# A mixture-of-experts decoder step: empty slots out of range in the DMA adds, index tables by pass, h2 rows stored once

## What was changed

Slots without a token get an index of 8,192 or more (`FAR`), out of range for the gather and, now, for the add too; the dump rows go. The add has an index of its own (`idx_a`), which picks an accumulator by pass (`ACCS`), so that h2 is stored once in HBM and not twice. The tables of own expert and of valid slots are made by pass, by eight more small matmuls against `sel_ranks`. Three fills with zeros and the fill of the dump rows go. The copy of the transposed activation moves from VectorE to ScalarE (`act_turn`).

```diff
-ACC2 = 1024
-DUMP = 2 * ACC2
+NACC = 2
+FAR = 8192
...
+def make_accumulators():
+    used = [-1] * NACC
+    chosen = []
+    for u, tiles in enumerate(UNITS):
+        ranks = list(dict.fromkeys(t[0] for t in tiles))
+        free = sorted(range(NACC), key=lambda a: used[a])[:len(ranks)]
+        for a in free:
+            used[a] = u
+        chosen.append(dict(zip(ranks, free)))
...
 def moe_sync(sp):
-            sp.wait_ge(s("st_h2"), 32 * NT)
+            sp.wait_ge(s("st_h2"), 16 * NT)
...
 def pool_gather(pool, u):
-                                    bounds_check=ACC2 + TT - 1, oob_is_err=False).then_inc(s(f"gathered{u % XBUF}"), 16)
+                                    bounds_check=TT - 1, oob_is_err=False).then_inc(s(f"gathered{u % XBUF}"), 16)
...
 def pool_scatter(pool, u):
-            pool.indirect_dma_start(sum_dram, bass.IndirectOffsetOnAxis(idx[:, u % IDX:u % IDX + 1].bitcast(U32), axis=0),
-                                    ys[u % 2], None, bounds_check=DUMP + P - 1, compute_op=ALU.add
+            pool.indirect_dma_start(sum_dram, bass.IndirectOffsetOnAxis(idx_a[:, u % IDX:u % IDX + 1].bitcast(U32), axis=0),
+                                    ys[u % 2], None, bounds_check=NACC * TT - 1, oob_is_err=False, compute_op=ALU.add
                                     ).then_inc(s("scattered"), 16)
...
+        def act_turn(act, u):
+            act.wait_ge(s("pe_at"), NT + u + 1)
+            if u >= 2:
+                act.wait_ge(s("pe_down"), NT + u - 1)
+            nc.scalar.copy(actT[u % 2], bank[3][:, 0:256].rearrange("p (k t) -> p k t", k=2)).then_inc(s("d_at"), 1)
...
 def dve_unit(dve, u):
-            dve.wait_ge(s("pe_at"), NT + u + 1)
-            if u >= 2:
-                dve.wait_ge(s("pe_down"), NT + u - 1)
-            nc.vector.tensor_copy(actT[u % 2], bank[3][:, 0:256].rearrange("p (k t) -> p k t", k=2)).then_inc(s("d_at"), 1)
...
 def dve_meta(dve, u):
-            v.scalar_tensor_tensor(idx[:, b:b + 1], w[:, NE:NE + 1].bitcast(I32), keep_id[:, c:c + 1],
-                                   else_id[:, c:c + 1], ALU.bitwise_and, ALU.bitwise_or)
+            v.scalar_tensor_tensor(idx[:, b:b + 1], w[:, NE:NE + 1], valid[:, u:u + 1], else_x[:, u:u + 1], ALU.mult, ALU.add)
+            v.scalar_tensor_tensor(idx_a[:, b:b + 1], w[:, NE:NE + 1], valid[:, u:u + 1], else_a[:, u:u + 1], ALU.mult, ALU.add)
...
 def sort():
+                for a_, table in enumerate((emat, count_mat)):
+                    for q in range(4):
+                        t = mmul(bank[7][32 * q:32 * q + 32, 64 * a_:64 * a_ + NU], table[:, 0:32],
+                                 rank_mat[:, NE + NU * q:NE + NU * q + NU], True, True)
...
-            gap = ACC2 - TT
-            for rows_, n_ in ((h2_dram[TT:ACC2, :], 4), (sum_dram[TT:ACC2, :], 4), (sum_dram[ACC2 + TT:DUMP, :], 4)):
-                sp.dma_start(rows_.rearrange("r w -> (r w)").rearrange("(p a z) -> p a z", p=P, a=n_),
-                             bc(zeros[:, 0:gap * D // P // n_].unsqueeze(1), [P, n_, gap * D // P // n_])).then_inc(s("st_zero"), 16)
...
-                if n_ == 0:
-                    sp.dma_start(sum_dram[DUMP:DUMP + P, :], acc[:, i, :]).then_inc(s("st_x"), 16)
                 sp.wait_ge(s("d_h2"), n_ + 1)
-                for first in (0, ACC2):
-                    sp.dma_start(h2_dram[first + P * i:first + P * i + r_, :], h2row[0:r_, i, :]).then_inc(s("st_h2"), 16)
+                sp.dma_start(h2_dram[P * i:P * i + r_, :], h2row[0:r_, i, :]).then_inc(s("st_h2"), 16)
```

More of the change, by code:

```diff
@@ L108 @@
 IDX = 8
-def unit_column(u):
-    r, _, width, first = UNITS[u][0]
-    return (r if first == 0 else HEAVY + r) if width == 128 else HEAVY + SUPER + (r - HEAVY) // 2
+def make_accumulators():
[7 more added lines that the diff above has]
+        chosen.append(dict(zip(ranks, free)))
+    name = {a: n for n, a in enumerate(sorted(range(NACC), key=lambda a: -used[a]))}
+    return [{r: name[a] for r, a in c.items()} for c in chosen]
+ACCS = make_accumulators()
 def lists_landed(u):
@@ L194, in kernel_program @@
         h2T = at(45760, KD * TT).rearrange("p (k t) -> p k t", k=KD)
[L195 to L199, removed]
+        FIN_AT = (SLOT_AT[4], SLOT_AT[5])
+        fin = [at(a, NT * D).rearrange("p (t d) -> p t d", t=NT) for a in FIN_AT]
+        gain_f = at(47872, D)
+        fin_sq = [at(SLOT_AT[4] + NT * D, D), at(SLOT_AT[5] + NT * D, D)]
+        NSEL = NE + 4 * NU
+        rank_mat, count_mat = arena[0:NE, 384:384 + NSEL], arena[0:NE, 64:192]
+        sel_ranks = arena[0:NE, 704:704 + NSEL]
         key_row, key_col, rank_col = arena[0:NE, 192:256], arena[0:NE, 256:257], arena[0:NE, 258:259]
@@ L243, in kernel_program @@
         order_f, order_i, cnt_s = cosf[:, 0:64], cosf[:, 64:128].bitcast(I32), cosf[:, 128:192]
-        pair_e, pair_cnt = cosf[:, 192:208], cosf[:, 208:224]
-        NCOL = HEAVY + SUPER + HEAVY // 2
-        valid = cosf[:, 224:224 + NCOL]
+        own_e, valid = cosf[:, 192:192 + NU], cosf[:, 192 + NU:192 + 2 * NU]
+        unit_row, unit_acc = mask_m[:, 0:NU], mask_m[:, 64:64 + NU]
+        gate_cmp = bbf[:, 448:512]
         xs0f = xs0[:].rearrange("p a g n -> p (a g n)")
[L248 to L252, removed]
+        else_x, else_a = xs0f[:, 0:NU], xs0f[:, 64:64 + NU]
+        gate, idx, idx_a = xs0f[:, 128:128 + IDX], xs0f[:, 136:136 + IDX].bitcast(I32), xs0f[:, 144:144 + IDX].bitcast(I32)
+        gate_o, idx_o, idx_ao = xs0f[:, 152:153], xs0f[:, 153:154].bitcast(I32), xs0f[:, 154:155].bitcast(I32)
+        n_more_i = xs0f[0:1, 156:157].bitcast(I32)
         lists = [prmf[:, 66 * b:66 * b + GW] for b in range(META)]
@@ L260, in kernel_program @@
         pair_je, pair_rem, pair_ok = at(JT + 688, JP), at(JT + 712, JP), at(JT + 736, JP)
-        job_keep, job_else = at(JT + 760, JP).bitcast(I32), at(JT + 784, JP).bitcast(I32)
-        h2_dram = nc.dram_tensor("h2_rows", [ACC2 + TT, D], F32, kind="Internal").ap()
+        job_else, job_else_a = at(JT + 760, JP), at(JT + 784, JP)
+        h2_dram = nc.dram_tensor("h2_rows", [TT, D], F32, kind="Internal").ap()
         tab = nc.dram_tensor("expert_lists", [TAB, GW], F32, kind="Internal").ap()
         tab_list = tab[0:NE * CAP, :].rearrange("(e c) w -> e c w", e=NE)
-        sum_dram = nc.dram_tensor("sum_rows", [DUMP + P, D], F32, kind="Internal").ap()
+        sum_dram = nc.dram_tensor("sum_rows", [NACC * TT, D], F32, kind="Internal").ap()
         qkv_dram = nc.dram_tensor("qkv_samples", [3, NS, 512], F32, kind="Internal").ap()
@@ L373, in moe_sync @@
             sync_weights(sp, 2)
-            sp.wait_ge(s("st_x"), 16 * (NT + 1))
+            sp.wait_ge(s("st_x"), 16 * NT)
             sp.wait_ge(s("d_h2"), NT)
@@ L384, in moe_sync @@
                     for b in range(4):
[L385 removed]
+                        sp.dma_start(sum_dram[TT + SEQ:2 * TT, 256 * b:256 * b + 256],
                                      sh_samp[32 * b:32 * b + NS, :]).then_inc(s("st_sh"), 16)
                 else:
[L388 removed]
+                    sp.dma_start(sum_dram[TT + P * i:TT + P * i + P, :], sh_out[n_]
                                  ).then_inc(s("st_sh01" if n_ < 2 else "st_sh"), 16)
@@ L399, in moe_sync @@
                 r_ = rows_of(n_)
-                for buf, first in ((fin_a, 0), (fin_b, ACC2)):
-                    sp.dma_start(buf[n_][0:r_, :], sum_dram[first + P * i:first + P * i + r_, :]).then_inc(s(f"ld_tok{i}"), 16)
+                for a in range(2):
+                    sp.dma_start(fin[a][0:r_, n_, :], sum_dram[TT * a + P * i:TT * a + P * i + r_, :]
+                                 ).then_inc(s(f"ld_tok{i}"), 16)
             for n_, i in enumerate(LATE):
@@ L404, in moe_sync @@
                 if i == TE:
-                    sp.dma_start(outs["y_sample"][:, 0, :], fin_a[n_][0:NS, :]).then_inc(s("st_out"), 16)
+                    sp.dma_start(outs["y_sample"][:, 0, :], fin[0][0:NS, n_, :]).then_inc(s("st_out"), 16)
                 else:
-                    sp.dma_start(outs["y_prompt"][0, P * i:P * (i + 1), :], fin_a[n_]).then_inc(s("st_out"), 16)
+                    sp.dma_start(outs["y_prompt"][0, P * i:P * (i + 1), :], fin[0][:, n_, :]).then_inc(s("st_out"), 16)
             sp.wait_ge(s("st_out"), 16 * (5 + NT))
@@ L461, in moe_pool @@
                                             ).then_inc(s("st_tab"), 16)
-            pool.wait_ge(s("st_h2"), 32 * NT)
+            pool.wait_ge(s("st_h2"), 16 * NT)
             pool.wait_ge(s("d_zero"), 3)
@@ L465, in moe_pool @@
                 pool_gather(pool, u)
-            pool.wait_ge(s("st_x"), 16 * (NT + 1))
+            pool.wait_ge(s("st_x"), 16 * NT)
             pool.wait_ge(s("st_sh01"), 32)
@@ L484, in pool_more @@
         def pool_more(pool, k):
-            settle(pool, "ov_dve", 4 * k + 2, 3 * k)
+            settle(pool, "ov_dve", 3 * k + 2, 3 * k)
             pool.indirect_dma_start(xg[0], None, h2_dram, bass.IndirectOffsetOnAxis(idx_o.bitcast(U32), axis=0),
[L487 to L490, removed]
```

(90 more changed lines are left out.)

6 lines of the change are left out of this document (3 added, 3 removed).

## The computation

```python
def moe(h, w_router, router_bias, w_gate_e, w_up_e, w_down_e, w_gate_sh, w_up_sh, w_down_sh):
    ...
    _, eidx = lax.top_k(jnp.where(emask, sel, -jnp.inf), TOP_K)
    w = jnp.take_along_axis(scores, eidx, axis=1)
    w = w / jnp.sum(w, axis=-1, keepdims=True) * ROUTED_SCALE
    gates = jnp.einsum('tk,tke->te', w, jax.nn.one_hot(eidx, N_EXPERTS, dtype=jnp.float32)).astype(h.dtype)
    hg = jnp.einsum('td,edf->tef', h, w_gate_e)
    hu = jnp.einsum('td,edf->tef', h, w_up_e)
    act = jax.nn.silu(hg) * hu * gates[..., None]
    routed = jnp.einsum('tef,efd->td', act, w_down_e)
    shared = (jax.nn.silu(h @ w_gate_sh) * (h @ w_up_sh)) @ w_down_sh
    return routed + shared
# the layer: h2 = rmsnorm(x, norm2); y = rmsnorm(x + moe(h2), final_norm)
```

## Baseline

| | before |
|---|---|
| median of 3 runs | 1157.16 us (1156.03 to 1158.11) |
| the profiled execution: time, span | 1158.64 us, 1156.8 us |
| granted TensorE clock, mean | 0.941 |
| PE busy | 1013.1 us (88%) |
| VectorE (DVE), ScalarE (ACT), GpSimd (POOL) busy | 435.0, 200.5, 261.6 us |
| DMA | 308.98 MB, mean 267 GB/s |
| software queue (q0) over the span | 16,256 packets, 45.40 MB, 16.2% of 16 engines |

### Its profile

The page is one execution under the profiler, slowest core; times in us unless marked ns, Lnnn a source line. Parts: engine busy times, 40 slices in busy tenths (PEclk is TensorE's granted clock), DMA queues, the critical chain, the costliest instruction groups (busy, mean ns, idle before and its releaser), DMA issues.

```text
span 1156.8 us, 11769 instructions
## 1 busy us (share of the span) xinstructions
PE 1013.1 (88%) x3825; PEld 504.2 (44%) x3825; DVE 435.0 (38%) x1036; ACT 200.5 (17%) x401; POOL 261.6 (23%) x320
## 2 busy tenths in 40 slices
PE   5989987979888977899999979988999969997950
PEld 3564555556445533344444434433444424443420
DVE  6866467766936541223121212212122112221214
ACT  5150032312222211111111101111111101111112
POOL 2900056030300661021212112112021202222110
PEclk9989998989988988899999989999899979998995
DMA  9932020221353259699999999999999999999846
GB/s 330 407 148 74 1 73 1 91 67 74 109 206 126 74 227 415 258 356 367 380 368 380 367 386 383 366 381 380 373 375 349 377 379 353 340 371 369 293 87 225
DMA packets 72175, 308.98 MB, mean 267 GB/s; under 512 B 18529, under 2 KB 19585, under 8 KB 47153
## 3 DMA queue, kind: packets, MB, share of 16 engines
q1 hardware_dynamic: 48112, 261.07, 56.7%
q0 software_dynamic: 16256, 45.40, 16.2%
q10 hardware_dynamic: 7744, 1.73, 0.8%
HBM read 262.60 MB, written 55.79 MB: 275 GB/s over the span
## 4 chain that ended last, share of the span: by engine, by line
PE 68%; DMA 12%; DVE 8%; issue 6%; ACT 4%; POOL 2%; SPq 1%; POOLq 0%; DVEq 0%; ACTq 0%
PE bank L912 43%; PE bank L1839 20%; DMA sum_rows<-arena,xs 6%; PE bank L929 4%; DVE arena L1487 3%; DMA sum_rows<-arena 2%; POOL expert_lists L459 2%; DMA arena<-h_rows,xs 1%; PE bank L950 1%; DMA arena<-sum_rows 1%; ACT arena L1156 1%; ACT arena L1143 1%; DVE arena L1818 1%; DVE arena L1800 1%; DMA qkv_samples<-arena 1%
## 5 line engine op out<-in xcount | busy, mean ns | idle before, releaser
L912 PE MATMUL bank<-arena 128*128 128x512 f32 (+4 forms) x1890 | 630.2, 586 | 54.6 <-issue 34.2
L912 PEld LDWEIGHTS bank<-arena 128*128 128x128 f32 (+2 forms) x1890 | 249.2, 169 | 358.7 <-issue 343.6
L1839 PE MATMUL bank<-arena 128*128 128x512 f32 (+9 forms) x1208 | 308.3, 442 | 30.6 <-DVE arena L1487 8.3
L1839 PEld LDWEIGHTS bank<-arena 128*128 128x128 f32 (+4 forms) x1208 | 172.4, 191 | 160.0 <-issue 128.4
L449 POOL DMA_INDIRECT sum_rows<-arena,xs x52 | 81.7, 1571 | 497.8 <-DVE xs L667 301.0
L638 DVE SCALAR_TENSOR_TENSOR arena<-arena,xs,bank 128x256 f32<-128x256 f32 x52 | 34.7, 667 | 365.1 <-issue 326.6
L635 DVE COPY arena<-bank 128x512 f32<-128x512 f32 x52 | 36.0, 692 | 141.8 <-PE bank L912 130.8
L513 ACT ACTIVATE arena<-bank 128x256 f32<-128x256 f32 x52 | 20.0, 385 | 392.4 <-PE bank L912 287.3
L1487 DVE TENSOR_TENSOR arena<-arena 64x512 f32<-64x512 f32 (+8 forms) x79 | 69.6, 882 | 6.5 <-DMA arena<-o_samples 3.9
L440 POOL DMA_INDIRECT arena<-h_rows,xs x52 | 54.2, 1042 | 60.0 <-DVE xs L667 45.2
L929 PEld LDWEIGHTS bank<-ident,arena 128*128 128x128 f32 x416 | 47.3, 140 | 31.8 <-issue 28.0
(11 more groups left out here) (230 smaller groups left out, 513.4 us busy)
## 6 DMA issues: line engine op xcount, KB each, us to landing
arena<-in_w_gate_e SPq DMA_DIRECT2D x64, 1024.0 KB, 20.4
arena<-in_w_up_e SPq DMA_DIRECT2D x64, 1024.0 KB, 33.6
arena<-in_w_down_e SPq DMA_DIRECT2D x64, 1024.0 KB, 30.8
arena<-in_w_in SPq DMA_DIRECT2D x5, 2048.0 KB, 12.4
expert_lists<-arena SPq DMA_DIRECT2D x1, 8482.5 KB, 28.8
sum_rows<-arena SPq DMA_DIRECT2D x9, 512.0 KB, 26.2
arena<-in_x_prompt SPq DMA_DIRECT2D x8, 512.0 KB, 5.7
arena<-in_w_out SPq DMA_DIRECT2D x2, 2048.0 KB, 8.2
```

The lines of the kernel that those rows point to most:

```text
L912: return nc.tensor.matmul(o, l, r, start=start, stop=stop, skip_group_check=True)
L1839: return nc.tensor.matmul(o, l, r, start=start, stop=stop, skip_group_check=True, **kw)
```

## On the chip

The edit hardly moved the run time (-0.44%).

The changed kernel takes 1153.81 us (median of 12 runs, 1152.16 to 1156.80) beside 1158.22 us for the kernel before in the same runs: a ratio of 0.9956, 95% interval 0.9942 to 0.9971. Some 4 us came, where 43 were forecast. The profiled execution has a time of 1154.29 us and a span of 1152.1 us, at a mean clock of 0.946.

The account below looks back on a forecast made before the run. PE was taken to set the end of the routed passes, held back by weights at the DMA limit; 1157 - 39 (removed adds) - 2 (last adds) - 2 (shorter low-clock stretches) = 1114 us, 1098 to 1134 in 8 cases of 10.

Parts of the forecast that it names:

- What bounds the passes: Pass over the routed experts: PE sets the end but loses about 36 of 640 us, weights arriving at the DMA limit.
- The floor near 595 us: Pass over the routed experts: PE can use nearly all of the weights' gain, down to near 595 us.
- What the dropped adds free: Routed passes: some 2,330 removed adds, at 0.27 us of one engine each, are worth 39 us of all 16 DMA engines.
- The weights behind them move up by that much: Routed passes: weight loads queued behind the removed adds come 39 us earlier, and PE can use nearly all of it.
- The two smaller terms: Shared expert's store: its 27 us wait behind five experts' weights stays; end of kernel: the last adds may give 2 us back.
- The operations on idle engines: The extra index operation and the copy moved from DVE to ACT go to engines with much idle time.
- The clock: Routed passes: low clock behind the stalls costs some 10 us; shorter low-clock stretches give 2 us.
- The way to the other side that it named: Software queue: out-of-range index costs almost a packet, weights gain nothing, extra operations delay passes: 1162 us; slower by over 0.2%: 0.05.

## Afterwards

### Why the prediction was wrong: a load waits for its busiest engine, not for the mean

The prediction was 1114 us; 1153.81 us were measured.

- **What bounds the passes: right.** It said that PE sets the end but loses some 36 us because weights arrive at the limit of the DMA engines. Where the slots were dealt evenly over the engines, that wait was gone, PE ran at clock 1.00 from 480 to 1040 us, and the kernel took 1110.88 us. The floor near 595 us that it gave PE was about right: PE worked 592.04 of the same 640 us there.
- **What the dropped adds free: right in kind, a little small.** It took 39 us of all 16 DMA engines, from 0.27 us a row. The share of the software queue, which carries the gathers and adds, fell from 27.8% to 20.5% of 600 us, 44 us. The median packet of an add takes 0.327 us and that of a gather 0.159 us, so 0.27 was a mean of the two.
- **The step that failed: "The weights behind them move up by that much".** It took the 16 DMA engines as one pool. Each packet of an add or a gather goes to an engine fixed by its partition: the landings of both split into 8 early and 8 late where the tokens were dealt to the first four of every eight slots before the others. Every load of weights has a part on each engine and is complete with the last one: in the changed kernel 31.5 us of PE's waits (34.2 before) remained, and those over 1.5 us each ended 0.09 us after the last of the landings of a pair of gate and up loads. The tokens fill a list from its first slot, so the empty slots are always the last ones: dropping them spares the engines of the high slots, while the engine of the first slots keeps nearly all of its adds, and its gathers.

With p for the slot's partition, 0 to 127, the rule that fits the landings is engine = 8 (p div 64) + (p div 4) mod 8. The Trainium skill states it in "DMA: Bandwidth & Descriptors", section "The descriptor swizzle", for a transfer of 1 MiB to 128 partitions; the trace agrees: with the adds of slots 0 to 47 left out, the landings of an add fall into groups of 4, 4 and 8 engines, as that rule has it.

Counted by it with this input's tokens per expert, at 0.327 and 0.159 us a row, an estimate, the adds and gathers of the busiest engine take 199 us in the kernel before and 192 us after the change, while the mean falls from 177 to 126. Seven of the 51 us reach the engine that counts. With the tokens of each list dealt over the partitions, so that by this rule 32 successive tokens of a list of 128 slots fall two on each engine, and with every add kept that the change keeps, it has 141 us.

The weights add 64 x 24 packets of 0.309 us, their median, to every engine, 475 us. For the dealt kernel 475 + 141 makes 616 us, and its first and last weights are issued 617 us apart (417.0 to 1034.2). PE was busy throughout there, so its own pace and that of the busiest engine lie close together. For the changed kernel 475 + 192 makes 667 us, and the issues are 658 us apart (418.5 to 1076.1), with the last landing still to come.

The same count orders the runs in which 2,496 adds of the kernel before were left out, in four placements:

| slots whose adds are left out | busiest engine, us | time, us |
|---|---|---|
| p mod 8 < 3 | 197 | 1165.31 |
| even p among the first 24 of every 32 | 187 | 1153.85 |
| p < 48 | 176 | 1138.80 |
| p mod 4 = 0, and below 64 p mod 4 = 1 | 142 | 1113.66 |

The same number of adds left out, and 52 us between the first and the last. From the start of the passes to the last but one add these four took 653.6, 643.0, 628.5 and 603.9 us, the kernel before 650.4 (busiest engine 199 us), the changed one 646.0 (192) and the dealt one 604.0 (141). So the main cause of the measured outcome is that the change freed the DMA engines unevenly and left the busiest one, which the weights wait for, nearly as loaded as before. It is shown twice: by where adds are left out, and by dealing the slots with every token's add kept (1153.81 to 1110.88 us).

- **The two smaller terms: right.** The shared expert's store still waits (27.45 us, 27.13 before); the end is 2.2 us shorter, 2 forecast.
- **The operations on idle engines: right.** With the dump rows put back and the rest of the change kept, the kernel took 1160.87 us beside 1159.14 before.
- **The clock: open.** 2 us were forecast from shorter low-clock stretches. The stalls stayed; the granted clock was 0.96 from 920 to 960 us where it had been 0.83, but 0.91 from 760 to 800 us where it had been 0.96, and over the execution 0.946 beside 0.941. No run separates what that is worth.
- **The way to the other side that it named, an index out of range costing almost as much as a real packet: not so.** Such a packet is still there (the queue's count did not fall), but with 8 bytes and 9 ns.

What stays open: why the run with p mod 8 < 3 lies 6 us above the kernel before, when its busiest engine has about the same work. Its passes begin 3.8 us later and take 3.2 us more, as much as PE's waits for weights grew (34.2 to 37.4 us). A small index operation is added in it, as in the other three, whose passes begin 2.0 to 2.4 us later than in the kernel before.

### What to carry to other kernels

A DMA share near 1.0 is a mean over 16 engines. Before work is dropped from it, ask which DMA engine's work goes: here the loads spread over all 16 kept the pace of the fullest one. Where a mask empties the tail of a list, deal the entries over the partitions so that every DMA engine gets some of the taken ones; here that was an edit of two lines, worth 43 us beside the 4 of the change.

A falling DMA share at an unchanged time, and early landings of most engines beside late ones of a few, were the signs of it here.

### What the runs showed of the hardware that was not expected

- An index out of range does not remove the packet of an indirect add: the software queue had 16,256 packets before and after. It makes one of 8 bytes that takes 9 ns in the median, beside 327 ns for an add and 159 ns for a gather of 4,096 bytes.
- An add of 4,096 bytes holds a DMA engine twice as long as a gather of the same size, and longer than a weight packet of 8,192 bytes (309 ns).
- How many engines load a list depends on how its access pattern is cut. With the 128 rows of a list taken in 4 strides, and the 64 of a short one in 2, the 36 long and 32 short loads left 276 landings, as 4 and 2 engines and one entry more for each load would make (36 x 5 + 32 x 3); VectorE waited 374.3 us for lists and the kernel took 1229.13 us. In 16 and 8 strides there were 864 (36 x 16 + 32 x 9), and the wait was 21.6 us; in 32 and 16 strides 16 for each load, and the wait was 2.5 us. The Trainium skill, "DMA: Bandwidth & Descriptors", section "Why a DMA increments its semaphore by 16 and not by 1", says that such a load uses the largest number of engines up to 16 that divides the outermost sizes of both patterns, and that the issuing engine writes the rest of the 16 at once. The three counts agree.
